# A hybrid decoder layer: the down projection's first slabs, and the last norm, residual and stores, rearranged

**Profile.** How to read it: one execution, slowest core, us unless ns; L and a number is a source line. 1 busy time by engine, 2 the same in 40 slices (tenths; PEclk the granted TensorE clock), 3 DMA queues, 4 the chain that set the end, 5 groups by cost and what they waited for, 6 DMA issues and landing times.

```text
span 3104.7 us, 46438 instructions
## 1 busy us (share of the span) xinstructions
PE 2927.8 (94%) x18618; PEld 2682.9 (86%) x18618; DVE 1583.0 (51%) x2294; ACT 1028.8 (33%) x1315; POOL 210.5 (7%) x302
## 2 busy tenths in 40 slices
PE   5998999999999999999998997889999999979996
PEld 4666768888999999999998984788999999979995
DVE  1004106535787878787845341355555555553334
ACT  3101114433444444444444232333232323233332
POOL 0100301110111111111000000000000000000002
PEclk9999999989999999999999998899999999989998
DMA  4741635445555555555545557444555555535553
GB/s 147 145 115 55 183 122 180 160 156 170 145 142 150 136 149 137 150 136 151 137 132 160 136 214 250 145 128 143 149 149 149 149 149 149 144 103 151 151 151 101
DMA packets 691822, 455.44 MB, mean 147 GB/s; under 512 B 13342, under 2 KB 660990, under 8 KB 685566
## 3 DMA queue, kind: packets, MB, share of 16 engines
q1 hardware_dynamic: 679796, 414.59, 46.7%
q0 software_dynamic: 8944, 30.47, 3.8%
q10 hardware_dynamic: 3004, 9.30, 0.8%
HBM read 427.81 MB, written 26.51 MB: 146 GB/s over the span
## 4 chain that ended last, share of the span: by engine, by line
PE 91%; DVE 3%; DMA 2%; ACT 2%; issue 1%; POOL 0%; POOLq 0%; SPq 0%; ACTq 0%; DVEq 0%
PE psum L576 16%; PE psum L579 16%; PE psum L573 16%; PE psum L565 7%; PE psum L755 4%; PE psum L1098 3%; PE psum L1099 3%; PE psum L1100 3%; PE psum L909 2%; PE psum L760 2%; PE psum L647 1%; PE psum L887 1%; PE psum L1000 1%; PE psum L890 1%; PE psum L883 1%; DMA ring<-in_w_in 1%
## 5 line engine op out<-in xcount | busy, mean ns | idle before, releaser
L1240 DVE TENSOR_TENSOR w_low<-ring,w_high 128x2048 fp32r<-128x2048 f32 x262 | 606.6, 2316 | 371.2 <-ACT w_high L1740 371.1
L1740 ACT ACTIVATE w_high<-ring 128x2048 fp32r<-128x2048 f32 x264 | 504.1, 1911 | 615.7 <-PE psum L579 479.3
L576 PE MATMUL psum<-x_high,w_low 128*128 128x320 f32 x3328 | 525.6, 310 | 8.5 <-DVE w_low L1240 8.5
L573 PE MATMUL psum<-x_high,w_high 128*128 128x320 f32 x3328 | 528.6, 311 | 2.9 <-ACT w_high L1740 2.9
L576 PEld LDWEIGHTS psum<-x_high,w_low 128*128 128x128 f32 x3328 | 499.7, 189 | 9.1 <-DVE w_low L1240 9.0
L573 PEld LDWEIGHTS psum<-x_high,w_high 128*128 128x128 f32 x3328 | 495.9, 188 | 6.1 <-ACT w_high L1740 3.4
L579 PE MATMUL psum<-h_low,w_high 128*128 128x320 f32 x2880 | 451.7, 309 | 0.0
L579 PEld LDWEIGHTS psum<-h_low,w_high 128*128 128x128 f32 x2880 | 429.9, 188 | 0.0
L565 PE MATMUL psum<-h,ring 128*128 128x320 f32 x896 | 245.7, 437 | 7.5 <-DMA ring<-in_w_in 7.5
L565 PEld LDWEIGHTS psum<-h,ring 128*128 128x128 f32 x896 | 172.0, 192 | 80.5 <-issue 10.9
L1098 PE MATMUL psum<-y_high,w_down_high 128*128 128x320 f32 x704 | 219.5, 312 | 16.1 <-DVE w_low L1619 16.1
(11 more groups left out here) (380 smaller groups left out, 3390.0 us busy)
## 6 DMA issues: line engine op xcount, KB each, us to landing
ring<-in_w_in SPq DMA_DIRECT2D x128, 1024.0 KB, 5.5
ring<-in_w_up SPq DMA_DIRECT2D x88, 1024.0 KB, 5.6
ring<-in_w_down SPq DMA_DIRECT2D x64, 704.0 KB, 4.7
ring<-in_w_xk SPq DMA_DIRECT2D x16, 1024.0 KB, 5.1
ring<-in_w_xv SPq DMA_DIRECT2D x16, 1024.0 KB, 5.1
ring<-in_w_out SPq DMA_DIRECT2D x16, 1024.0 KB, 5.8
ring<-in_w_xq SPq DMA_DIRECT2D x16, 1024.0 KB, 5.8
ring<-in_w_xo SPq DMA_DIRECT2D x16, 1024.0 KB, 5.9
```

Source lines behind the costliest of these rows:

```text
L573: mm(out, w_hi[:, j % 2, k, :], x_hi[:, k, :], start=k == 0, stop=False)
L576: mm(out, w_lo[:, j, k, :], x_hi[:, k, :], start=False, stop=False)
L1240: V.tensor_tensor(w_lo[:, j], ring[:, j], w_hi[:, j % 2].bitcast(FP32), ALU.subtract).then_inc(N.slab_lo, 1)
L1740: F(w_hi[:, j % 2], ring[:, j], ACT.Copy).then_inc(N.slab_hi, 1)
```

**Old kernel.**

| | before |
|---|---|
| time, median of 3 runs (lowest to highest) | 3107.33 us (3107.12 to 3107.55) |
| the profiled execution's own time | 3106.26 us |
| its span in the trace | 3104.7 us |
| TensorE (PE) matmul, busy | 2927.8 us (94%) |
| DVE, busy | 1583.0 us (51%) |
| ACT, busy | 1028.8 us (33%) |
| POOL, busy | 210.5 us (7%) |
| granted TensorE clock, mean | 0.97 |
| DMA, mean over the span | 147 GB/s |

**Computes.**

```python
def conv_ffn(h, buf, w_up, conv_w, conv_b, w_down):
    T = h.shape[1]
    a, b = jnp.split(jnp.einsum('btd,de->bte', h, w_up), 2, axis=-1)
    a_ext = jnp.concatenate([buf.astype(a.dtype), a], axis=1)
    c = conv_b + sum(conv_w[j] * a_ext[:, j:j + T] for j in range(CONV_W))
    y = jax.nn.gelu(c) * b
    return jnp.einsum('btf,fd->btd', y, w_down), a_ext[:, T:]
...
    h = rms_norm(x, p['g_pre_ffn'])
    y, new_buf = conv_ffn(h, conv_buf, p['w_up'], p['conv_w'], p['conv_b'], p['w_down'])
    x = x + rms_norm(y, p['g_post_ffn'])
```

**Modification.** SP (the stores of y, by 512 columns; `OUT_BANKS = (6, 7, 3, 0)`, `Y_CUT, Y_PARTS = 6, (1, 2, 4, 5)`):

```diff
-            sp.wait_ge(N.xo_edve, 6)
-            sp.wait_ge(N.xo_eact, 6)
-            sp.dma_start(O["y_prompt"][0].rearrange("(m p) d -> p m d", p=P), y_rows[:, 0:2]).then_inc(N.final_sent, 16)
-            sp.dma_start(O["y_sample"].rearrange("b t d -> (b t) d"), y_rows[0:NS, 2]).then_inc(N.final_sent, 16)
             sp.wait_ge(N.cn_evac, 11)
...
+            for q in range(4):
+                c = slice(q * 512, (q + 1) * 512)
+                sp.wait_ge(N.xo_eact, 3 * q + 3 - (q == 3))
+                if q == 3:
+                    sp.wait_ge(N.xo_edve, 1)
+                sp.dma_start(O["y_prompt"][0].rearrange("(m p) d -> p m d", p=P)[:, :, c], y_rows[:, 0:2, c])\
+                  .then_inc(N.final_sent, 16)
+                sp.dma_start(O["y_sample"].rearrange("b t d -> (b t) d")[:, c], y_rows[0:NS, 2, c]).then_inc(N.final_sent, 16)
+            sp.wait_ge(N.final_sent, 160)
```

TensorE (the waits of the down projection, and the transposes of the output):

```diff
                     for j in range(R):
-                        pe.wait_ge(N.y_low, j + 1)
                         pe.wait_ge(N.slab_lo, it * 8 + B_DOWN - B_MEM + 4 * e + j + 1)
                         for k in range(DOWN_K):
+                            if k == 0:
+                                pe.wait_ge(N.y_low, Y_PARTS[j])
+                            if j == 1 and k == Y_CUT:
+                                pe.wait_ge(N.y_low, Y_PARTS[j] + 1)
...
-            pe.wait_ge(N.n_x, 8 + KD)
-            i = 0
-            for m, (t0, rows) in enumerate(TOK):
-                for g in range(4):
-                    if i >= 2:
-                        pe.wait_ge(N.xo_eact if i % 2 else N.xo_edve, (i - 2) // 2 + 1)
...
+            for i in range(12):
+                q, m = i // 3, i % 3
+                t0, rows = TOK[m]
+                pe.wait_ge(N.n_x, 8 + q + 1)
+                if i >= 4:
+                    pe.wait_ge(N.xo_eact, i - 3)
+                for c in range(4):
+                    last = tr(bank(OUT_BANKS[i % 4])[0:rows, c * P:(c + 1) * P], xT[:, 4 * q + c, t0:t0 + rows], ident)
+                last.then_inc(N.xo_T, 1)
```

DVE:

```diff
-            for j in range(R):
-                dve.wait_ge(N.y_high, j + 1)
-                V.tensor_tensor(y_lo[j], yT[:, j * DOWN_K:(j + 1) * DOWN_K], y_hi[j].bitcast(FP32), ALU.subtract)\
-                    .then_inc(N.y_low, 1)
-                if j == 0:
-                    down_low(0, 0, 0)
-                    st.then(V.memset(sqacc, 0.0))
...
+            gates(1, 5)
+            y_low(0, slice(0, DOWN_K))
+            gates(6, FT // 2 - 7)
+            conv_gate(FT // 2 - 1, 0, True)
+            down_low(0, 0, 0)
+            down_low(0, 0, 1)
+            conv_gate(FT // 2 - 1, 1, False)
+            y_low(1, slice(0, Y_CUT))
+            y_low(1, slice(Y_CUT, DOWN_K))
+            st.then(V.memset(sqacc, 0.0))
+            y_low(2, slice(0, DOWN_K))
+            down_low(0, 0, 2)
+            y_low(3, slice(0, DOWN_K))
...
-            post_norm(5, G_POST_FFN, 2 * (1 + KD) + 1)
-            for i in range(0, 12, 2):
...
+            inverse_root(2, 5, 2 * (1 + KD) + 1)
+            dve.wait_ge(N.x_fetched, 16)
+            for q in range(4):
+                dve.wait_ge(N.n_t, 4 * q + 4)
+                st.then(V.tensor_tensor(chunk(hT, q), chunk(hT, q), bcast(rstd, 4), ALU.mult))
+                V.tensor_tensor(chunk(xT, q), chunk(xT, q), chunk(hT, q), ALU.add).then_inc(N.n_x, 1)
+            dve.wait_ge(N.xo_T, 11)
+            V.tensor_copy(y_rows[:, 1, 3 * 512:D], bank(OUT_BANKS[10 % 4])).then_inc(N.xo_edve, 1)
```

ACT (`scaled(f)` multiplies row tile f of hT by the gain of the norm; `down_high(..., first=True)` has no wait on `slab_used`), and POOL, which no longer adds the residual:

```diff
+            inputs(1, 6)
+            act.wait_ge(N.x_parked, 16)
+            act.wait_ge(N.y_done, 12)
+            y_high(0, slice(0, DOWN_K))
+            inputs(6, FT // 2 - 1)
             conv_input(FT // 2 - 1, 0, True)
+            down_high(0, 0, 0, first=True)
+            down_high(0, 0, 1, first=True)
             conv_input(FT // 2 - 1, 1, False)
...
+            y_high(1, slice(0, Y_CUT))
+            y_high(1, slice(Y_CUT, DOWN_K))
+            y_high(2, slice(0, DOWN_K))
+            down_high(0, 0, 2)
+            y_high(3, slice(0, DOWN_K))
+            down_high(0, 0, 3)
...
                 if not last:
                     down_high(it, e + 1, 0)
+                else:
+                    for f in range(KD - 1):
+                        scaled(f)
...
+            scaled(KD - 1)
             seed(5)
...
-            for i in range(1, 12, 2):
...
+            for i in range(12):
+                q, m = i // 3, i % 3
                 rows = TOK[m][1]
+                if i != 10:
+                    act.wait_ge(N.xo_T, i + 1)
+                    F(y_rows[0:rows, m, q * 512:(q + 1) * 512], bank(OUT_BANKS[i % 4])[0:rows], ACT.Copy).then_inc(N.xo_eact, 1)
```

More of the change, by code:

```diff
@@ L426, in hybrid_layer @@
         FREE = 2
+        Y_CUT, Y_PARTS = 6, (1, 2, 4, 5)
+        OUT_BANKS = (6, 7, 3, 0)
         ATT_S = float(P) ** -0.5
@@ L550, in _ @@
               .then_inc(N.final_sent, 16)
-            sp.wait_ge(N.final_sent, 64)
+            for q in range(4):
[7 more added lines that the diff above has]
+            sp.wait_ge(N.final_sent, 160)
         @block.tensor
@@ L1495, in between @@
                 inverse_root(3, nv + 1, mmv + KD)
[L1497 to L1501, removed]
             input_low(zq, zq_lo, IN_OUT, range(1, 4))
@@ L1609, in _, with gates, y_low @@
             conv_gate(0, 1, True, 6, 7)
[L1610 to L1616, removed]
+            def gates(first, count):
+                with dve.Fori(0, count) as it:
+                    st.enter(it, 2 * 8)
+                    conv_gate(it + first, 0, True)
+                    conv_gate(it + first, 1, True)
+                st.leave(count)
+            def y_low(j, c):
+                dve.wait_ge(N.y_high, Y_PARTS[j] + (c.start > 0))
+                V.tensor_tensor(y_lo[j][:, c], yT[:, j * DOWN_K + c.start:j * DOWN_K + c.stop], y_hi[j][:, c].bitcast(FP32),
+                                ALU.subtract).then_inc(N.y_low, 1)
             def down_low(it, e, j):
@@ L1620, in down_low, with down_tile @@
                     .then_inc(N.slab_lo, 1)
-            for j in range(R):
-                dve.wait_ge(N.y_high, j + 1)
-                V.tensor_tensor(y_lo[j], yT[:, j * DOWN_K:(j + 1) * DOWN_K], y_hi[j].bitcast(FP32), ALU.subtract)\
-                    .then_inc(N.y_low, 1)
-                if j == 0:
-                    down_low(0, 0, 0)
-                    st.then(V.memset(sqacc, 0.0))
-            def down_tile(it, e, last):
-                for j in range(1, R):
+            gates(1, 5)
[11 more added lines that the diff above has]
+            y_low(3, slice(0, DOWN_K))
+            def down_tile(it, e, last, first=False):
+                for j in range(3 if first else 1, R):
                     down_low(it, e, j)
@@ L1636, in down_tile @@
                 dve.wait_ge(N.bank_free, it * 2 + B_DOWN + FREE + e + 1)
-                st.then(V.tensor_tensor(ntmp, y, y, ALU.mult))
+                n = it * 2 + 2 * KD + e + 1
+                V.tensor_tensor(ntmp, y, y, ALU.mult).then_inc(N.sq_added, 1)
+                dve.wait_ge(N.sq_added, n)
                 st.then(V.tensor_tensor(sqacc, sqacc, ntmp, ALU.add))
-            with dve.Fori(0, KD // 2 - 1) as it:
-                st.enter(it, 4)
+            down_tile(0, 0, False, first=True)
+            down_tile(0, 1, False)
+            with dve.Fori(1, KD // 2 - 1) as it:
+                st.enter(it - 1, 2)
                 down_tile(it, 0, False)
                 down_tile(it, 1, False)
-            st.leave(KD // 2 - 1)
+            st.leave(KD // 2 - 2)
             down_tile(KD // 2 - 1, 0, False)
@@ L2057, in _, with inputs, y_high, down_high @@
             conv_input(0, 1, True)
-            with act.Fori(1, FT // 2 - 1) as it:
-                conv_input(it, 0, True)
-                conv_input(it, 1, True)
+            def inputs(first, end):
+                with act.Fori(first, end) as it:
+                    conv_input(it, 0, True)
+                    conv_input(it, 1, True)
+            def y_high(j, c):
+                F(y_hi[j][:, c], yT[:, j * DOWN_K + c.start:j * DOWN_K + c.stop], ACT.Copy).then_inc(N.y_high, 1)
+            def down_high(it, e, j, first=False):
+                act.wait_ge(slab_ready[j], it * 32 + 16 * (B_DOWN // R + e + 1))
+                if not first:
+                    act.wait_ge(N.slab_used, it * 8 + B_DOWN + 4 * e + j - 1)
+                F(wd_hi[:, j % 2], ring[:, j, 0:DOWN_K], ACT.Copy).then_inc(N.slab_hi, 1)
@@ L2078, in down_tile, with scaled @@
+            down_high(0, 0, 2)
+            y_high(3, slice(0, DOWN_K))
+            down_high(0, 0, 3)
+            def scaled(f):
+                act.wait_ge(N.sq_added, 2 * KD + f + 1)
+                F(hT[:, f], hT[:, f], ACT.Copy, scale=G_POST_FFN[:, f:f + 1]).then_inc(N.n_t, 1)
+            def down_tile(it, e, last, first=False):
+                for j in range(R if first else 1, R):
                     down_high(it, e, j)
```

(20 more changed lines are left out.)

**After the run.** Run time went down by 1.1%.

The changed kernel takes 3071.25 us (median of four runs, 3069.86 to 3075.18), against 3107.44 us before (3107.12 to 3107.73, four runs): a ratio of 0.9886, 95% interval 0.9868 to 0.9903, or 36 us less. The profiled execution took 3069.86 us, its span in the trace is 3068.2 us (before: 3104.7), so the spans differ by 36.5 us.

A forecast was written before the change was run, and what follows sets the result against it. The prediction took TensorE to bound the kernel except at the up-to-down projection step and the end. Gains of 16 us and 17.5 us, together 33.5, off 3107.3 gave about 3074 us, range 3067 to 3082.

The forecast's parts named there:

- TensorE bounds the kernel except at two places: Whole kernel: TensorE sets the time except at the up-to-down projection step and the end, and the change acts on both.
- The step gives back 16 us: Up-to-down projection step: about 20 us lost to two waits (16.1 us) and slower matmuls, of which 16 us return.
- Waits of 1.2, 2 and 1 us remain: First down slabs: j = 0 starts near 2729.7, j = 1 without wait, j = 2 waits about 2 us, j = 3 about 1.
- The quarter split inside the up projection is hidden: Up projection: splitting quarter 0 costs ACT 3 and DVE 4 us once, which their idle time there should hide.
- The additions end near 3076 in the old times: Kernel end: four chunks take DVE about 2.9 us each from 3064.14, so the last is ready near 3076.
- From the last addition to the last evacuation 4.5 us (3076 to 3080.5): Kernel end: the last chunk is ready near 3076; transposes and evacuations overlap and finish near 3080.5.
- About 6 us of stores remain: Kernel end: after evacuations only the last quarter of the stores, about 6 us, is left, ending near 3087.
- 17.5 forecast: Kernel end: shorter additions, overlapped transposes and evacuations, and only the last quarter of stores left together give 17.5 us.
- a better overlap at the end: Kernel end: an allowance beside the sum, by which better overlap may add 5 us of gain.
- The rival: waits in the loop that cost each of the 64 slabs 0.7 us: Down projection loop: rearranged waits empty TensorE 0.7 us per slab, 45 us lost, 3119 us; chance of slower 0.03.

**Why the prediction was right in its sum, and where it was off.**

The prediction was 3074 us, the measured time 3071.25 us. The main cause of the outcome is that TensorE hardly waits any more at the step from the up to the down projection, and that the steps of the end are shorter and run beside one another. By the traces this is 16.26 us at the step (from the moment y is complete to the last evacuation of the down projection, 327.23 us before and 310.97 after) and 21.18 us at the end (from there to the end of the span, 47.81 and 26.63 us).

- *TensorE bounds the kernel except at two places.* This is too much said. Of the 177 us in which TensorE stands empty before (3104.7 - 2927.8), some 130 lie ahead of 2150 us, in stages that the change doesn't touch; between 2150 and 2728.5 us it is full. The sum of the prediction doesn't use it.

- *The step gives back 16 us.* It gave 16.26, and with the step's part of the change alone it was the same 16.26. The prediction counted the waits and the slow slabs as about 20 us lost; the kernel before waited 9.74 and 6.41 us and then took 6.84 and 7.03 us for slabs of 4.81, 20.4 us in all. TensorE's first matmul of each of the two slabs:

```profile
2738.24 0.64 PE L1098 MATMUL psum<-y_high,w_down_high 128*128 128x320 f32 x1 [9.74 <-DVE w_low L1619]
...
2751.45 0.64 PE L1098 MATMUL psum<-y_high,w_down_high 128*128 128x320 f32 x1 [6.41 <-DVE w_low L1619]
```

  And ACT's row that waits for the first of them to be done:

```profile
2745.08 1.38 ACT L2067 ACTIVATE w_down_high<-ring 128x1408 fp32r<-128x1408 f32 x1 [0.66 <-PE psum L1100]
```

  The clock shows why the slabs were slow. The kernel before, from the first slab to the third:

```profile
2738.20:2745.00 6.80, 6.76 (x33) 6.54 (x33) 6.76 (x3) 6.22 (x3) 0.00 (x0) 0.72 0.01 2
2745.00:2751.40 6.40, 0.04 (x1) 0.00 (x0) 6.40 (x4) 1.38 (x1) 0.00 (x0) 0.80 0.39 113
2751.40:2758.50 7.10, 7.05 (x35) 7.05 (x36) 1.53 (x1) 0.02 (x1) 0.00 (x0) 0.70 0.00 0
2758.50:2763.30 4.80, 4.80 (x35) 4.80 (x34) 1.62 (x1) 1.38 (x2) 0.00 (x0) 1.00 0.53 152
```

  and the changed one over its first two slabs (columns: length, busy us of PE, PEld, DVE, ACT, POOL, granted clock, DMA share, GB/s):

```profile
2731.00:2742.40 11.40, 9.90 (x67) 9.64 (x67) 9.65 (x6) 11.40 (x6) 0.00 (x0) 1.00 0.44 128
```

With the first quarter of y split late and the rest of the change kept, the step was 7.85 us longer than with the whole change: 8.3 us of waiting, and a first slab of 7.9 us at a clock of 0.62.

- *Waits of 1.2, 2 and 1 us remain.* There were 1.56, 1.50 and 0.20 us, for y itself and for the third and fourth slabs. The walk through ACT's and DVE's queues, piece by piece, was good to 1 us in the sum (4.2 against 3.3). That the step still gave 16.26 and not 20.4 - 3.3 = 17.1 us is mostly in the first three slabs, which took 16.55 us, 0.6 more than three slabs and the wait of 1.50.

- *The quarter split inside the up projection is hidden.* It was: ACT's 3.14 us at 2283.80 and DVE's 3.83 us at 2286.97 lie in stretches where TensorE is busy 20.00 of 20 us, before and after. No wait of TensorE is recorded from 2200 to 2725 us.

- *The additions end near 3076 in the old times.* They did: 19.06 us after the last evacuation of the loop, where the prediction had 3076 - 3056.89 = 19.1. DVE's chunks are 1.49 us for each of the two operations, of which the prediction's 2.9 us per chunk are the sum. From the first scaling to the last addition it is 11.80 us, where it took 17.45 with the additions on POOL: 5.65 us of the end's gain.

- *From the last addition to the last evacuation 4.5 us (3076 to 3080.5).* This is the larger mis-sized term. It took 2.21 us, 2.3 less. The prediction names no row for the 4.5. In the kernel before, twelve groups of transposes and their evacuations took 10.29 us, after 12.36 us in which TensorE did nothing, and the granted clock was 0.50 from 3081 to 3084 us. In the changed kernel three of the four chunks are through before the last addition ends, the three groups that are left take TensorE 1.53 us, and the clock is 1.00 (from 3053 to 3063 us TensorE is never empty for more than 1.4 us). When the transposes were held back until all chunks were added, the clock was 0.50 when they began, and the last evacuation came 5.5 us later.

- *About 6 us of stores remain.* 5.36 us did, where the sum had 6.5 (3080.5 to 3087). The two terms, 2.3 and 1.1 us, are nearly all of the miss of the end: 17.5 forecast (its own terms, 3104.7 - 3087, give 17.7), 21.18 measured. The prediction had allowed for this side: a better overlap at the end was to add up to 5 us. The 5.36 us are not the last store alone, as the prediction had them: in one run with the first three chunks' stores left out, 3.72 us remained, so the last chunk waits some 1.6 us behind the earlier ones. With y sent in two stores at the end it was 9.26 us, so sending by columns gives 3.9 us. Before the change it was 12.82 us; the 3.6 us between that and 9.26 go with the stores of the convolution, which now go ahead (read from the difference, not tried alone).

- *The rival: waits in the loop that cost each of the 64 slabs 0.7 us.* Nothing of it: a slab takes 4.81 us before and after.

**What to carry to other kernels.**

A long wait of TensorE can cost more than its length: behind waits of 9.74 and 6.41 us the slabs ran at a lower clock, 4.25 us on top of 16.15, and the same held when one wait of 8.3 us was put back. Behind the waits of 1.56 and 1.50 us that remain, the clock stayed at 1.00. For work that must be done once between two stages, place each piece by walking the in-order queues of the engines that do it; what is ready early can be done inside the earlier stage where its idle time shows room, and the rest in the order in which the next stage needs it. At the end of a kernel, cut the chain into chunks that every engine passes on, and check whether the stores of the early chunks still stand in front of the last one: the chain of waits does not show that queue.

**What the runs showed of the hardware.**

The same code after the same 2.5 us without matmuls kept its clock in some executions and lost it in others: from 3047.40 us the changed kernel's granted clock is 1.00, and in the kernel whose transposes of y were held back until all chunks were added, identical up to there, it is 0.50. Of the eight kernels' traces three kept it and five lost it there. The last evacuation of y doesn't come later for it, as DVE's additions set the pace: the kernel that sent only the last columns lost the clock at the same place (0.57 from 3049.7 to 3052.0 in its trace) and still took 21.28 us from the loop's last evacuation to that of y, as the changed kernel took 21.27.

```profile
3047.40:3050.00 2.60, 2.21 (x17) 1.17 (x18) 2.48 (x4) 2.16 (x5) 0.00 (x0) 1.00 0.00 0
```

```profile
3047.40:3050.00 2.60, 2.60 (x13) 1.39 (x14) 2.49 (x4) 1.57 (x3) 0.00 (x0) 0.50 0.00 0
```

The first line is the changed kernel, the second the one with the transposes held back: in the same 2.60 us TensorE did 17 against 13 transposes.

The stores may pay for it all the same. The kernel with the new end but the old step lost the clock there (0.61 from 3068.4 to 3071.0). Its first store of y went out 14.51 us after the loop's last evacuation, in place of 13.64 in the changed kernel, and its last store of y_prompt 0.83 us after the last evacuation, in place of 0.03; the span ended 6.51 us after that evacuation, in place of 5.36. The kernel with the first quarter of y split late kept the clock and had 13.64, 0.03 and 5.37 us. So about 1.2 us of the end's gain seem to hang on whether the clock is kept; this is read from one execution of each kernel, and no run set the clock on purpose.
